# Weight halves moved 64 bytes up a partition, to the same place modulo 128 as the activation halves

### What does this kernel compute?

```python
h = _rmsnorm(x, norm_mix_g[l]) * (1.0 + sc1) + sh1
z = h @ even_w_in[e]                       # or odd_w_in
...                                        # recurrence, attention, pooling
mixed = jnp.concatenate([o_a, o_b], axis=-1) @ even_w_out[e]   # or odd_w_out
x = x + g1 * mixed
h = _rmsnorm(x, norm_ffn_g[l]) * (1.0 + sc2) + sh2
gate, val = jnp.split(h @ w_up, 2, axis=-1)
...                                        # 3-tap convolution of gate
x = x + g2 * ((jax.nn.silu(gate) * val) @ w_down)
```

### Which lines change?

```diff
         w_raw = sb("w_raw", [P, RAW, UNIT])
-        at_w = place[0]
+        place[0] += 64
         w_hi = sb("w_hi", [P, SPLIT, UNIT], F32R)
         w_lo = sb("w_lo", [P, SPLIT, UNIT], F32R)
         ada_raw = sb("ada_raw", [P, 2, 1024])
...
         poolw = sb("poolw", [P, 4, P])
 
-        place[0] += (64 - (place[0] - at_w)) % 128
+        place[0] += (64 - place[0]) % 128
         h_at = place[0]
         h_hi = sb("h_hi", [P, KT, T], F32R)
         h_lo = sb("h_lo", [P, KT, T], F32R)
```

### What did one profiled run look like?

One profiled execution on the slowest core, in us unless ns is written; L12 is line 12 of the kernel. 1 busy time (PEld: TensorE's weight loads), 2 busy tenths in 40 slices (PEclk: granted clock), 3 DMA queues, 4 the chain that ended last, 5 costly groups with the idle time before them and its releaser, 6 DMA issues.

```text
span 834.1 us, 16770 instructions
## 1 busy us (share of the span) xinstructions
PE 763.8 (92%) x6573; PEld 728.1 (87%) x6573; DVE 589.9 (71%) x821; ACT 421.9 (51%) x658; POOL 81.5 (10%) x88
## 2 busy tenths in 40 slices
PE   3399998996798999999997999999898999999997
PEld 3299997675597999999996999999787999999997
DVE  3876687769967999976436677875647788886442
ACT  4244456340435666665325356555545666666332
POOL 0111114300010110000001000900001300000001
PEclk9699998559999999999998999999999999999999
DMA  9989987330463899965681698675314878865511
GB/s 359 361 235 328 304 288 245 102 101 2 132 189 105 268 284 290 275 202 203 214 282 58 224 316 279 235 233 180 101 28 126 251 220 239 239 213 203 196 50 51
DMA packets 160339, 171.23 MB, mean 205 GB/s; under 512 B 5210, under 2 KB 142371, under 8 KB 159267
## 3 DMA queue, kind: packets, MB, share of 16 engines
q1 hardware_dynamic: 153955, 147.49, 55.7%
q0 software_dynamic: 6336, 23.07, 7.8%
HBM read 169.49 MB, written 1.05 MB: 204 GB/s over the span
## 4 chain that ended last, share of the span: by engine, by line
PE 77%; DVE 13%; ACT 3%; DMA 3%; issue 2%; SPq 1%; POOL 0%; DVEq 0%; POOLq 0%; ACTq 0%
PE acc L1173 54%; PE big L1173 12%; DVE w_lo L789 3%; DMA ada_raw<-in_ada_w 2%; DVE mod_acc L858 2%; DVE qk L314 2%; PE big L1366 2%; PE acc L1371 2%; PE aux L1277 1%; ACT w_hi L525 1%; DVE mod_acc L799 1%; PE aux L1343 1%; DVE o_rms L997 1%; DVE work L832 1%; PE big L1496 1%
## 5 line engine op out<-in xcount | busy, mean ns | idle before, releaser
L1173 PE MATMUL acc<-h_hi,w_hi 128*128 128x256 f32 x1248 | 352.2, 282 | 16.4 <-DVE h_lo L839 15.0
L1173 PE MATMUL acc<-h_lo,w_hi 128*128 128x256 f32 x1248 | 349.5, 280 | 0.0
L1173 PE MATMUL acc<-h_hi,w_lo 128*128 128x256 f32 x1248 | 349.2, 280 | 0.0
L789 DVE TENSOR_TENSOR w_lo<-w_raw,w_hi 128x1024 fp32r<-128x1024 f32 x220 | 266.6, 1237 | 113.6 <-ACT w_hi L525 113.6
L525 ACT ACTIVATE w_hi<-w_raw 128x1024 fp32r<-128x1024 f32 x220 | 224.5, 1050 | 94.2 <-PE acc L1173 82.9
L1173 PEld LDWEIGHTS acc<-h_hi,w_hi 128*128 128x128 f32 x1248 | 238.4, 191 | 18.7 <-issue 16.6
L1173 PEld LDWEIGHTS acc<-h_lo,w_hi 128*128 128x128 f32 x1248 | 238.6, 191 | 0.3
L1173 PEld LDWEIGHTS acc<-h_hi,w_lo 128*128 128x128 f32 x1248 | 238.3, 191 | 0.0
L1173 PE MATMUL big<-hid_hi,w_hi 128*128 (+1 forms) x308 | 85.5, 278 | 0.0
L1173 PE MATMUL big<-hid_lo,w_hi 128*128 (+1 forms) x308 | 85.1, 276 | 0.0
L1173 PE MATMUL big<-hid_hi,w_lo 128*128 (+1 forms) x308 | 85.1, 276 | 0.0
(11 more groups left out here) (216 smaller groups left out, 966.7 us busy)
## 6 DMA issues: line engine op xcount, KB each, us to landing
w_raw<-in_ffn_w_up SPq DMA_DIRECT2D x88, 512.0 KB, 5.1
ada_raw<-in_ada_w POOLq DMA_DIRECT2D x44, 512.0 KB, 6.0
w_raw<-in_ffn_w_down SPq DMA_DIRECT2D x44, 512.0 KB, 4.2
w_raw<-in_odd_w_in SPq DMA_DIRECT2D x40, 512.0 KB, 5.3
w_raw<-in_even_w_in SPq DMA_DIRECT2D x32, 512.0 KB, 5.7
ada_raw<-in_ada_w SPq DMA_DIRECT2D x30, 512.0 KB, 4.2
ada_first<-in_ada_w SPq DMA_DIRECT2D x5, 1024.0 KB, 8.0
w_raw<-in_even_w_out SPq DMA_DIRECT2D x8, 512.0 KB, 5.5
```

Source lines behind the costliest of these rows:

```text
L789: dve.tensor_tensor(w_lo[:, n % SPLIT, part], w_raw[:, n % RAW, part], w_hi[:, n % SPLIT, part].bitcast(F32), ALU.subtract).then_inc(s_lo, 1)
L1173: ins = pe.matmul(dst, lhsT, rhs, start=start and n == 0, stop=stop and n == 2, skip_group_check=True)
```

### How long did it take before?

| what | before |
|---|---|
| median time, 3 runs | 845.68 us |
| profiled execution: time / span of its trace | 835.8 / 834.1 us |
| TensorE matmul busy | 763.8 us (92%) |
| weight load busy (overlaps it) | 728.1 us (87%) |
| VectorE busy | 589.9 us (71%) |
| ScalarE busy | 421.9 us (51%) |
| mean DMA rate over the span | 205 GB/s |

### Faster or slower?

New time over old: 1.0261, so slower.

With the change the kernel takes 862.45 us (median of 4 runs, 859.05 to 863.18) against 842.07 us in the runs of the kernel before beside them (837.07 to 846.37): a ratio of 1.0261, 95% interval 1.0207 to 1.0316. The profiled execution took 859.05 us with a span of 857.3 us, 23.2 us above that of before.

What follows compares the result with a forecast made beforehand. The prediction took the kernel to be bound by TensorE, with line 1173's products 66% of the chain that ended last. With nothing added or removed and sharing the place taken as free, its terms summed to about zero: 845 us, range 835 to 880.

Steps and rivals of the forecast that it cites:

- the shifted tiles' writers: Lo half's subtraction, 1.237 us, two per unit beside 5.4 us of TensorE: a few per cent would hardly reach the end.
- sharing the place costs nothing: Plain 32-bit matmuls: att and ze, both 64 off, step 0.2125 us; pmean and poolw, 64 apart, 0.214 us.
- The likeliest case: Whole kernel: changes sum to about zero, 845 us; within 1% given chance 0.50.
- one step for all stretches: Line 1173 products: matmuls start every 0.113 us with activations moving, 0.114 us with weights moving, whichever operand lies 64 off.
- The rival: Product matmuls: load and stream contend for the same piece of memory, 35 us lost, 880 us; slower by over 1% 0.35.
- The 0.0066 us beyond the columns: Product matmul step: excess over 0.1067 us for 256 columns at 2.4 GHz; contention assumed to cost that much once more.

### Why was the prediction wrong?

**The main cause.** The prediction expected no change, 845 us, and the kernel became 2.6% slower, 862.45 us. TensorE loads the next operand while it streams the present one, and the change put the two at the same place modulo 128 bytes, where they had been 64 bytes apart. At the full clock the step from one product matmul to the next then rose from 114.48 to 118.83 ns on average. Over some 5,150 such steps, which make up most of the chain that sets the end, that is 22.4 us, nearly the 23.2 us by which the span grew. It is the place relative to each other: with both operands at a multiple of 128 bytes the kernel took 857.5 us and the step was again 118.83 ns; with both moved, so that they lay 64 bytes apart once more, it took 840.7 us against 838.6 us of the kernel before beside it. With only the other shifted tiles moved it took 847.1 us at a step of 115.37 ns, so the step of 118.83 ns is not theirs. That the period is 128 bytes, and not some other one, is not shown: with the activations another 128 bytes further up, still 64 apart modulo 128, the kernel took 852.3 us.

The timelines show that a load and a stream are under way together (PEld is the load). Of the kernel before, at 470 us, and of the kernel after, at 670 us:

```profile
470.06 0.28 PE L1173 MATMUL acc<-h_hi,w_hi 128*128 128x256 f32 x1
470.06 0.19 PEld L1173 LDWEIGHTS acc<-h_lo,w_hi 128*128 128x128 f32 x1
```

```profile
670.02 0.29 PE L1173 MATMUL acc<-h_hi,w_hi 128*128 128x256 f32 x1
670.03 0.19 PEld L1173 LDWEIGHTS acc<-h_lo,w_hi 128*128 128x128 f32 x1
670.15 0.28 PE L1173 MATMUL acc<-h_lo,w_hi 128*128 128x256 f32 x1
670.15 0.19 PEld L1173 LDWEIGHTS acc<-h_hi,w_lo 128*128 128x128 f32 x1
```

The next load starts within 10 ns of the matmul's start, before as after; what the change altered is only where the two read. That these two reads hinder each other is argued from this and from what the runs exclude; no run separates them. The Trainium skill, "TensorE: Matmul & The Clock Gate", section "Step-by-step: what each phase is for", says that there are two independent read ports and that loading the next tile's weights takes no read bandwidth from the running matmul. The runs here speak against the second statement for the fast 32-bit type: moving nothing but addresses changed the step by 4.35 ns.

**Right: the kernel is bound by TensorE, and the shifted tiles' writers did not matter.** The products of line 1173 were 66% of the chain that ended last and became 73%. The subtraction that makes the lo halves took 1238 ns after 1237. Nor is it a clash with other engines: by the starts in the trace after, the steps during which neither VectorE nor ScalarE ran have a mean of 118.75 ns, those with both running 118.86 ns.

**Wrong: "sharing the place costs nothing".** The likeliest case, no change, rested on plain 32-bit matmuls whose operands shared the place and that still started every 0.2125 us. So the cost of one shared place was put at nothing, where it measured 4.35 ns a step in the fast type. The prediction named the weakness, that the plain matmuls stream at half the rate, and still gave no change the largest chance, 0.50, against 0.35 for a loss of over 1%. The plain type shows nothing of the cost: the pooling's matmuls (pmean and poolw), which the change brought from 64 bytes apart to the same place, kept their 0.214 us. The fast type shows nothing of it either when the clock is at its lower level, 1.2 GHz. The timeline of TensorE after, at a granted clock of 0.50:

```profile
467.12 0.42 PE L1173 MATMUL acc<-h_hi,w_lo 128*128 128x256 f32 x1
...
469.68 0.41 PE L1173 MATMUL acc<-h_hi,w_lo 128*128 128x256 f32 x1
```

Twelve steps take 2.56 us, 0.2133 us each, which is 256 columns at 1.2 GHz and nothing more, though the operands share the place. The kernel before, at the same granted clock and with the operands 64 bytes apart, takes as long for twelve:

```profile
42.13 0.41 PE L1173 MATMUL acc<-h_lo,w_hi 128*128 128x256 f32 x1
...
44.69 0.41 PE L1173 MATMUL acc<-h_lo,w_hi 128*128 128x256 f32 x1
```

So at half the rate the place makes no difference that shows, in either type, and rows at half the rate could not stand for the stream at the full one.

**Wrong: one step for all stretches.** The prediction read a step of 0.113 us in one stretch and 0.114 us in another, and took it for the kernel's. The kernel before has two. Product matmuls in stretches of 30 us of its trace (busy time and number of matmuls, of loads, granted clock, DMA share, GB/s; a count includes one or two that were under way at the start):

```profile
280.00:310.00 30.00, 30.00 (x267) 30.00 (x267) 1.00 0.95 292
465.00:495.00 30.00, 30.00 (x257) 30.00 (x256) 1.00 0.90 290
660.00:690.00 30.00, 30.00 (x267) 30.00 (x266) 1.00 0.80 232
```

And of the kernel after:

```profile
280.00:310.00 30.00, 30.00 (x255) 30.00 (x255) 1.00 0.93 279
465.00:495.00 30.00, 28.45 (x223) 28.48 (x224) 0.91 0.57 184
660.00:690.00 30.00, 30.00 (x255) 30.00 (x255) 1.00 0.73 210
```

Before, the stretch at 465 already ran ten matmuls short, at the same clock, with the same instruction on the same engine and without a wait: 117.8 ns a step instead of 113.3. That was a sign, in the trace of before, that something other than the columns can set the step at the full clock. After, the stretch at 465 has a part at the lower clock (0.91); by the starts at the full clock, no run of over 70 steps without an interruption has a mean under 118.6 ns. The fast pattern is gone, and that is most of the loss: three quarters of the steps going from 113.3 to 117.8 ns would be 3.4 of the 4.35 ns, an estimate; the rest is that the step after lies 1 ns above even the slower pattern of before.

**The rival's direction was right, its size was not.** As the strongest way to the other side the prediction named load and stream contending, at 0.0066 us more for each of 5,280 matmuls, 35 us and 880 us in all. The step did grow with the shared place, as that rival says. Measured were 4.35 ns for some 5,150 steps, 22.4 us, and a time of 862.45 us. Two things made the forecast loss too large. The 0.0066 us beyond the columns was taken as the price of one clash, without a row that says so; from the fast pattern to the mean of after the rise is 118.83 - 113.3 = 5.5 ns. And a quarter of the steps of before were in the slower pattern already, which leaves 4.35 ns.

### What carries over to other kernels?

Where a matmul stream runs back to back at the full clock with a new load for each matmul, count matmuls per stretch over the whole trace before taking one step for all: two steady counts at the same clock and without any wait mean that no single step describes the kernel. Then the byte offsets of the loaded and the streamed tile within a partition are worth a try, as a pair: here the fast step appeared only with the two 64 bytes apart modulo 128, and moving both together did not matter. All halves have to keep the distance: with only the lo halves of the weights (and the tiles behind them) moved, the kernel lost 1.8%. And rows of another type or another clock cannot vouch for the stream in question: the plain 32-bit matmuls at half the rate showed no loss.

### What did the runs show of the hardware that was not expected?

- A stream of 128x128 loads and 256 columns at the full clock has steady patterns of its own, 113.3 and 117.8 ns a step with the operands 64 bytes apart, which hold through hundreds of matmuls. The two longest stretches have some 1,465 steps each, more than half of all, and by the starts each ran in one pattern from end to end, so that each alone is worth 6.6 us, an estimate. Both were fast in the trace of the kernel before (span 834.1 us). One of the two was slow with weights and activations moved together (841.4 us) and with only the other tiles moved (840.7 us), and both were slow with the activations 128 bytes further up (852.9 us). Executions of the kernel before ranged from 835.5 to 853.9 us; the two patterns differ by 4.5 ns, 23 us over 5,150 steps, which is enough for that range; one trace of that kernel does not show that the patterns make it. What picks the pattern at the start of a stretch stays open.
- Only the fastest pattern gets near what a page states: the Trainium skill, "TensorE: Matmul & The Clock Gate", section "Back-to-back issue gap", gives N/2.4 + 2.5 ns for the isolated gap of a single matmul at the full clock, an estimate of 109.2 ns for 256 columns. The fastest steady step here was 113.3 ns.
- By the tiles' sizes the distance from weights to activations was tried at only four values modulo 512: 192 and 320 bytes allow the fast pattern, 128 and 160 do not. The two slowest kernels, the change and the one with both operands at a multiple of 128, share the distance of 128. That the rule is one of 128 bytes fits these four but is not settled by them: a distance that is a multiple of 256 was not run, and 320 spent most of its time in the slower pattern (852.3 us).
